# Router logits from the un-normed rows of the residual stream, with the norm folded into the router's matrix and bias

**Profile.** How to read it: one execution, slowest core, us unless ns; L and a number is a source line. 1 busy time by engine, 2 the same in 40 slices (tenths; PEclk the granted TensorE clock), 3 DMA queues, 4 the chain that set the end, 5 groups by cost and what they waited for, 6 DMA issues and landing times. The chain is left out here.

```text
span 2068.9 us, 26625 instructions
## 1 busy us (share of the span) xinstructions
PE 1721.9 (83%) x9184; PEld 875.8 (42%) x9185; DVE 689.8 (33%) x1235; ACT 438.6 (21%) x842; POOL 255.1 (12%) x369
## 2 busy tenths in 40 slices
PE   5999999899799789997638999999978889756560
PEld 2443344745345334443317446555444344333230
DVE  3404765743311111111124447775332111111115
ACT  3204453211001110111124125553101101101002
POOL 1002440311101000101023200000111000101001
PEclk9999999999899899999778999999989899977775
DMA  9887754420789999999972102001459999999994
GB/s 371 281 272 240 257 166 147 177 112 31 305 336 400 413 420 411 419 412 408 423 277 71 75 0 92 1 1 35 193 224 393 416 415 407 418 415 422 420 390 152
DMA packets 99608, 559.64 MB, mean 271 GB/s; under 512 B 17188, under 2 KB 37376, under 8 KB 59976
## 3 DMA queue, kind: packets, MB, share of 16 engines
q1 hardware_dynamic: 87152, 524.49, 63.7%
q0 software_dynamic: 7744, 20.98, 2.9%
q10 hardware_dynamic: 4632, 13.11, 1.7%
HBM read 522.88 MB, written 40.91 MB: 273 GB/s over the span
## 5 line engine op out<-in xcount | busy, mean ns | idle before, releaser
L2170 PE MATMUL exp_gps<-moew_wg,all_hT 128*64 128x512 f32 (+1 forms) x480 | 246.9, 640 | 51.8 <-DMA moew_wu<-in_moe_w_up 46.1
L2164 PE MATMUL exp_gps<-moew_wg,all_hT 128*32 128x256 f32 x1088 | 164.9, 471 | 124.5 <-DMA moew_wu<-in_moe_w_up 117.5
L2171 PE MATMUL exp_ups<-moew_wu,all_hT 128*64 128x512 f32 (+1 forms) x480 | 244.8, 635 | 0.0
L588 PE MATMUL abp_ps<-ab_w,all_hT 128*128 128x512 f32 x384 | 169.8, 597 | 0.6 <-PE abp_ps L592 0.3
L2164 PE MATMUL exp_ups<-moew_wu,all_hT 128*32 128x256 f32 x1088 | 164.8, 471 | 0.0
L2164 PEld LDWEIGHTS exp_gps<-moew_wg,all_hT 128*32 128x32 f32 x1088 | 73.5, 135 | 197.8 <-issue 171.8
L2170 PEld LDWEIGHTS exp_gps<-moew_wg,all_hT 128*64 128x64 f32 (+1 forms) x480 | 79.3, 171 | 179.5 <-issue 178.4
L2319 DVE TENSOR_TENSOR all_hT<-all_hT,exp_ups 64x512 f32<-64x512 f32 (+1 forms) x30 | 20.7, 690 | 371.3 <-ACT all_hT L2255 371.3
L2211 PE MATMUL exp_yps<-moew_wd,all_hT 128*64 128x512 f32 (+1 forms) x240 | 115.1, 596 | 0.6 <-DMA moew_wd<-in_moe_w_down 0.6
L2213 PE MATMUL exp_yps<-moew_wd,all_hT 128*64 128x512 f32 (+1 forms) x240 | 115.1, 596 | 0.0
L588 PEld LDWEIGHTS abp_ps<-ab_w,all_hT 128*128 128x128 f32 x384 | 71.4, 190 | 99.1 <-issue 97.5
(11 more groups left out here) (428 smaller groups left out, 2502.1 us busy)
## 6 DMA issues: line engine op xcount, KB each, us to landing
moew_wg<-in_moe_w_gate SPq DMA_DIRECT2D x64, 2048.0 KB
moew_wu<-in_moe_w_up SPq DMA_DIRECT2D x64, 2048.0 KB
moew_wd<-in_moe_w_down SPq DMA_DIRECT2D x64, 2048.0 KB, 39.2
all_X<-in_ada_w SPq DMA_DIRECT2D x40, 1024.0 KB, 8.2
ys<-abp_zero SPq DMA_DIRECT2D x32, 448.0 KB, 8.7
ab_w<-in_ab_w_in SPq DMA_DIRECT2D x6, 2048.0 KB, 9.4
ab_rows<-in_ada_w SPq DMA_DIRECT2D x6, 1024.0 KB, 16.0
ys<-abp_zero SPq DMA_DIRECT2D x11, 512.0 KB, 6.8
```

Source lines behind the costliest of these rows:

```text
L588: last = nc.tensor.matmul(ps[i % RB][:], hT[:, kk, what * P:(what + 1) * P], w[n % S][:, kk, :], start=(kk == 0), stop=(kk == KD - 1))
L2164: last = nc.tensor.matmul(bank[lo + j * Q:lo + (j + 1) * Q, 0:HC], x[:, k, 0:Q], wt[:, k, j * HC:(j + 1) * HC], start=(k == 0), stop=(k == ...
L2170: nc.tensor.matmul(gps[0:rows, :], x[:, k, 0:rows], w.g[q][:, k, :], start=(k == 0), stop=(k == KD - 1))
L2171: last = nc.tensor.matmul(ups[at:at + rows, :], x[:, k, 0:rows], w.u[q][:, k, :], start=(k == 0), stop=(k == KD - 1))
```

**Old kernel.**

| | us |
|---|---|
| time, median of 3 runs (2069.66 to 2071.59) | 2070.62 |
| span of the profiled execution | 2068.9 |
| PE busy | 1721.9 (83%) |
| DVE busy | 689.8 (33%) |
| ACT busy | 438.6 (21%) |
| POOL busy | 255.1 (12%) |

**Reference program.**

```python
def rmsnorm(x, g):
    y = xf * lax.rsqrt(jnp.mean(xf * xf, axis=-1, keepdims=True) + EPS)
    return (y * g.astype(jnp.float32)).astype(x.dtype)

def modulate(h, shift, scale):
    return h * (1.0 + scale) + shift

# in hier_moe(h, ...): h is modulate(rmsnorm(x, g), shift, scale), D_MODEL = 1024
group_p = jax.nn.softmax(hf @ group_w + group_b, axis=-1)                    # 4 groups
g_top, g_sel = lax.top_k(group_p, 1)
e_logits = (hf @ expert_w + expert_b).reshape(t_count, MOE_GROUPS, MOE_PER_GROUP)
```

**Modification.** The logits are computed from the transposed raw row of X. The router's matrix is multiplied by the columns of g(1+scale), once for each stream. The product of shift and router matrix is added to the router's bias, and the result for a tile is multiplied by the inverse root as it leaves PSUM. To get these, the shift, scale and gain vectors are loaded as rows of 128, turned into columns by one transpose behind the first tile's products, and each shift column is spread over 128 columns by VectorE, so that a product gives the bias in every partition. The normed rows are still made and stored for the experts, beside the logits. Each half of a row is transposed when that half of X is ready; the transposes of tile t-1 now stand between the two products of tile t. Of the last tile, the logits come first, and then VectorE makes both scale and shift of the normed row. The wait for the stored rows moves from the end of the stage to SP and GpSimd in the experts' stage. The same edits are made in `mla_output`, with one stream.

```diff
+        mods, layer, lo = self.c.mods, self.layer, self.sub * 3 * DM
+        for st in self.streams:
+            sp.dma_start(self.laid[2 * st * KD:(2 * st + 2) * KD, :],
+                         mods[st, layer, lo:lo + 2 * DM].rearrange("(k p) -> k p", p=P)).then_inc(self.laid_ready, 16)
...
+    def turn_columns(self, pe):
+
+        R = (2 * len(self.streams) + 1) * KD
+        pe.wait_ge(self.laid_ready, 16 * (len(self.streams) + 1))
+        self.nc.tensor.transpose(self.side[:, 0:R], self.laid[0:R, :], self.c.ident[0:R, 0:R]).then_inc(self.cols_tr, 1)
+
+    def router_columns(self, dve):
+
+        V, S = self.nc.vector, len(self.streams)
+        dve.wait_ge(self.cols_tr, 1)
+        V.tensor_copy(self.cols[:].rearrange("p a k -> p (a k)"), self.side[:, 0:(2 * S + 1) * KD]).then_inc(self.cols_set, 1)
+        dve.wait_ge(self.cols_set, 1)
+        for st in self.streams:
+            V.scalar_tensor_tensor(out=self.cols[:, 2 * st + 1, :], in0=self.cols[:, 2 * st + 1, :], scalar=1.0,
+                                   in1=self.cols[:, 2 * S, :], op0=ALU.add, op1=ALU.mult).then_inc(self.cols_set, 1)
+            V.tensor_copy(self.h[:, st, :].rearrange("p (k n) -> p k n", k=KD),
+                          self.cols[:, 2 * st, :, None].to_broadcast([P, KD, P])).then_inc(self.spread, 1)
+        dve.wait_ge(self.cols_set, 1 + S)
+        dve.wait_ge(self.rw_ready, 64)
+        for st in self.streams:
+            V.tensor_tensor(self.rws[:, st], self.rw[:], self.cols[:, 2 * st + 1, :, None].to_broadcast([P, KD, ROUTES]),
+                            ALU.mult).then_inc(self.rws_set, 1)
+
+    def shift_rows(self, pe):
+
+        S = len(self.streams)
+        pe.wait_ge(self.spread, S)
+        pe.wait_ge(self.rw_ready, 64)
+        for st in self.streams:
+            for k in range(KD):
+                last = self.nc.tensor.matmul(self.side[:, st * ROUTES:(st + 1) * ROUTES], self.h[:, st, k * P:(k + 1) * P],
+                                             self.rw[:, k, :], start=(k == 0), stop=(k == KD - 1))
+            last.then_inc(self.shift_done, 1)
+
+    def router_bias(self, dve):
+
+        S = len(self.streams)
+        dve.wait_ge(self.shift_done, S)
+        self.nc.vector.tensor_tensor(self.rbs[:], self.side[:, 0:S * ROUTES].rearrange("p (s n) -> p s n", s=S),
+                                     self.rb[:, None, :].to_broadcast([P, S, ROUTES]), ALU.add).then_inc(self.rws_set, 1)
+        dve.wait_ge(self.rws_set, S + 1)
+
     def logits(self, pe, t):
 
-        if t == 0:
-            pe.wait_ge(self.rw_ready, 64)
-        pe.wait_ge(self.ev_act, t + 1)
-        pe.wait_ge(self.ev_dve, t + 1)
-        for k in range(KD):
-            last = self.nc.tensor.matmul(self.lps[:, t, :], self.c.hT[:, k, t * P:(t + 1) * P], self.rw[:, k, :],
-                                         start=(k == 0), stop=(k == KD - 1))
+        st = self.stream(t)
+        pe.wait_ge(self.rws_set, len(self.streams))
+        if t >= 1:
+            pe.wait_ge(self.lg_out, t)
+        for half in range(2):
+            pe.wait_ge(self.ev_dve if half else self.ev_act, t + 1)
+            for k in range(4 * half, 4 * half + 4):
+                last = self.nc.tensor.matmul(self.lps[:, t, :], self.c.hT[:, k, t * P:(t + 1) * P], self.rws[:, st, k, :],
+                                             start=(k == 0), stop=(k == KD - 1))
         last.then_inc(self.lg_done, 1)
 
-    def logits_out(self, dve):
-
-        dve.wait_ge(self.rw_ready, 64)
-        dve.wait_ge(self.lg_done, self.T)
-        self.nc.vector.tensor_tensor(self.c.lg[:, 0:self.T, :], self.lps,
-                                     self.rb[:, None, :].to_broadcast([P, self.T, ROUTES]), ALU.add).then_inc(self.lg_out, 1)
+    def logits_out(self, dve, t):
+
+        dve.wait_ge(self.lg_done, t + 1)
+        self.nc.vector.scalar_tensor_tensor(out=self.c.lg[:, t, :], in0=self.lps[:, t, :], scalar=self.rstd[:, t:t + 1],
+                                            in1=self.rbs[:, self.stream(t), :], op0=ALU.mult, op1=ALU.add).then_inc(self.lg_out, 1)
 
     def store(self, sp):
 
-        if self.h_out is None:
-            return
         for t in range(self.T):
-            sp.wait_ge(self.h_done, t + 1)
+            sp.wait_ge(self.h_done, t + 1) if t + 1 < self.T else sp.wait_ge(self.last_h, 1)
             sp.dma_start(self.h_out[(self.t0 + t) * P:(self.t0 + t + 1) * P, :],
                          self.h[:, t % self.HB, :]).then_inc(self.h_stored[t % self.HB], 16)
-        for i in range(self.HB):
-            sp.wait_ge(self.h_stored[i], 16 * (self.T // self.HB))
 
...
-    def scale(self, dve, link, t):
-
-        self.inverse(dve, link, t)
-        st = 1 if self.t0 + t < CT else 0
+    def scale(self, dve, t):
+
         if t >= self.HB:
-            dve.wait_ge(self.tr_done, 2 * (t - self.HB) + 2)
-            if self.h_out is not None:
-                dve.wait_ge(self.h_stored[t % self.HB], 16 * (t // self.HB))
+            dve.wait_ge(self.h_stored[t % self.HB], 16 * (t // self.HB))
         self.nc.vector.scalar_tensor_tensor(out=self.h[:, t % self.HB, :], in0=self.c.X[:, self.t0 + t, :],
-                                            scalar=self.rstd[:, t:t + 1], in1=self.mb[:, st, 1, :],
+                                            scalar=self.rstd[:, t:t + 1], in1=self.mb[:, self.stream(t), 1, :],
                                             op0=ALU.mult, op1=ALU.mult).then_inc(self.scaled, 1)
 
-    def shift(self, pool, t):
-
-        st = 1 if self.t0 + t < CT else 0
-        pool.wait_ge(self.scaled, t + 1)
+    def shift(self, eng, add, t):
+
+        eng.wait_ge(self.scaled, t + 1)
         h = self.h[:, t % self.HB, :]
-        self.nc.gpsimd.tensor_add(h, h, self.mb[:, st, 0, :]).then_inc(self.h_done, 1)
-
-    def bank(self, t, half):
-        return self.tp[2 * (t % self.pairs) + half]
+        add(h, h, self.mb[:, self.stream(t), 0, :], ALU.add).then_inc(self.h_done if t + 1 < self.T else self.last_h, 1)
 
     def transpose(self, pe, t):
 
-        pe.wait_ge(self.h_done, t + 1)
         for half in range(2):
-            if t >= self.pairs:
-                pe.wait_ge(self.ev_dve if half else self.ev_act, t - self.pairs + 1)
+            self.x_half(pe, t, half)
+            if t >= 1:
+                pe.wait_ge(self.ev_dve if half else self.ev_act, t)
             for j in range(4):
                 k = 4 * half + j
-                last = self.nc.tensor.transpose(self.bank(t, half)[:, j, :], self.h[:, t % self.HB, k * P:(k + 1) * P],
+                last = self.nc.tensor.transpose(self.tp[half][:, j, :], self.c.X[:, self.t0 + t, k * P:(k + 1) * P],
                                                 self.c.ident[:])
             last.then_inc(self.tr_done, 1)
 
...
-            norm.first_half(act, NT - 1)
+                if t + 1 == NT:
+                    norm.first_half(act, t)
+                norm.square(act, t)
 
...
             dve.wait_ge(c.x_ready, 16 * NT)
             for t in range(NT):
                 if t >= 1:
-                    norm.scale(dve, link, t - 1)
-                add_gated(nc, dve, link, c, gate, t, 0, ps, tmp, mm, x_done)
+                    norm.inverse(dve, link, t - 1)
+                    norm.scale(dve, t - 1)
+                add_gated(nc, dve, link, c, gate, t, 0, ps, tmp, mm, x_done, 0)
                 if t >= 1:
                     norm.second_half(dve, t - 1)
-            norm.scale(dve, link, NT - 1)
+                add_gated(nc, dve, link, c, gate, t, 0, ps, tmp, mm, x_done, 1)
+                if t == 0:
+                    norm.router_columns(dve)
+                    norm.router_bias(dve)
+                if t >= 1:
+                    norm.logits_out(dve, t - 1)
             norm.second_half(dve, NT - 1)
-            norm.logits_out(dve)
+            norm.inverse(dve, link, NT - 1)
+            norm.logits_out(dve, NT - 1)
+            norm.scale(dve, NT - 1)
+            norm.shift(dve, V.tensor_tensor, NT - 1)
 
         @block.gpsimd
         def _(pool):
-            for t in range(NT):
-                norm.shift(pool, t)
+            for t in range(NT - 1):
+                norm.shift(pool, nc.gpsimd.tensor_tensor, t)
 
         @block.tensor
         def _(pe):
@@ -1122,26 +1168,26 @@
                     if n >= 4:
                         recurrent(n)
                     retained(n)
+                    if n % 2 == 0 and t >= 1:
+                        norm.transpose(pe, t - 1)
+                if t == 0:
+                    pe.wait_ge(tr_ev, NT)
+                    norm.turn_columns(pe)
+                    norm.shift_rows(pe)
                 if t >= 1:
-                    norm.transpose(pe, t - 1)
-                if t == 2:
-                    pe.wait_ge(tr_ev, NT)
-                if t >= 2:
-                    norm.logits(pe, t - 2)
-            norm.logits(pe, NT - 2)
+                    norm.logits(pe, t - 1)
             norm.transpose(pe, NT - 1)
```

(124 more changed lines are left out.)

**After the run.** Slower: a run takes 0.64% more time than it did.

With the change the kernel takes 2085.25 us (median of 6 runs, 2078.6 to 2088.36), beside 2071.11 us of the kernel before (2065.95 to 2074.91). The ratio is 1.0064, 95% interval 1.005 to 1.0077: 13.3 us slower, 10.4 to 15.9. The range ended at 2083.

A forecast was written before the change was run, and what follows sets the result against it. TensorE was taken to bound both output stages until the last product, then a chain through every engine. Layers add 5.4 and 3.5 us, loads perhaps about 1: together +9, damped a little to 2078.5 us, range 2072 to 2083.

The forecast's parts named there:

- The tail loses 6.2 us in each layer: Behind each output stage's last product: a new tail without GpSimd's shift and slow logits, estimated 8.6 us, 6.2 less per layer.
- TensorE waits 4.4 and 3.2 us in the first tile: First tile: TensorE waits for VectorE's gate, add and two spreads, about 4.4 us in layer 0, 3.2 in layer 1.
- The lowered clock costs 1.7 us in each layer: First tile, at the shift's products: 1.7 us added per layer for a clock lowered by the wait.
- The products themselves and the woven transposes: Shift's products 3.7 and 1.9 us; another tile's transposes and logits before the last product, 2.9 per layer; layer 0 saves 1.1.
- The two layers together add 5.4 and 3.5 us: Both output stages: sums of wait, shift's products with clock, extra tile and shorter tail, +5.4 in layer 0, +3.5 in layer 1.
- Behind the stages about 1 us is added, and the whole is damped to 7.9: Weights' loads waiting for the last stored row may add about 1 us; together +9, damped a little for what overlaps.

**Why the prediction was wrong.**

The main cause of the slowdown is the preparation behind the first tile's products. TensorE takes its instructions in order, and stands still for 2.92 us in layer 0 and 2.24 in layer 1 until VectorE has gated, added and spread the shift columns; then its granted clock falls from 1.00 to 0.50, in layer 0 from about 434 to 440.5 us. With the same work made earlier, where it hides behind the early products, the kernel took 2072.59 us instead of 2085.25, a ratio to the kernel before of 1.0008 instead of 1.0064. That recovers 11.6 of the 13.3 us, give or take 3.4. Added alone to the kernel before, the preparation cost 16.4 us.

**The direction was right, the time was not.** 2078.5 was forecast, with 2083 as the upper end; 2085.25 was measured. The cost of the preparation stood in the forecast; the step that failed is what it put behind the stages. The steps of the sum, one by one:

- **The tail loses 6.2 us in each layer: right.** It measured 6.3 us in layer 0 (16.05 to 9.77) and 6.2 in layer 1 (16.37 to 10.17). The logits of the last tile run at 1.95 us instead of 3.60, in a tail from which TensorE's wait of 2.44 us for GpSimd is gone. As a difference the step was right; the row itself was ready 8.0 us behind the last gate, not 8.6, and the stage's end took 0.5 us more behind it than before.
- **TensorE waits 4.4 and 3.2 us in the first tile: oversized.** It waited 2.92 and 2.24. The step took the spread at 1.17 us, from a two-input operation of the same width; the spread is a one-input copy from SBUF to SBUF and took 0.69. That is 0.96 of the 1.5 us in layer 0 and 0.48 of the 1.0 in layer 1; the rest is in the small steps, which ran closer together than allowed for. The Trainium skill, "VectorE: DVE Perf Modes", section "The perf-mode tier table (the rule you actually need)", puts f32 tensor_copy in SBUF one mode above tensor_tensor. The trace agrees: 0.69 us for the copy, 1.22 for a tensor_tensor of the same 1024 columns.
- **The lowered clock costs 1.7 us in each layer: right in layer 1, half in layer 0.** In layer 0 the shift's products took 5.3 us to the next product's start, against 3.5 with the wait gone, and the eight output products behind them 5.1 against 3.4: 3.5 us in all. In layer 1 the sixteen products behind the shift's took 8.65 us to the next group's start instead of 6.96, 1.7 us. In layer 0 the price had been read from one group of products, and the slow clock outlasted that group. The Trainium skill, "TensorE: Matmul & The Clock Gate", section "HAM oscillation — how this bites in real kernels", describes a kernel in which each group of products behind a wait for the DMA starts at the gated clock. The trace agrees that the clock falls around such a wait, but not that it is down at the start: it was still 1.00 from 432 to 433.5 us, when the shift's products had begun, and 0.50 from 434 to 440.5. Only with the preparation alone added was it 0.50 from their start.
- **The products themselves and the woven transposes: about right.** The shift's products cost 3.66 and 1.87 us at full clock, for 3.7 and 1.9. The transposes and logits that now stand ahead of the last product, less the old wait for GpSimd, were not timed by themselves; what the other terms leave of the stages is about 1.5 us in layer 0 and 2.9 in layer 1, for 1.8 and 2.9.
- **The two layers together add 5.4 and 3.5 us: close.** The stages measured +5.3 and +2.6. That layer 0 agrees so well is in part luck, since the wait, 1.5 us too long, and the clock, 1.8 us too short, nearly cancelled; in layer 1 only the wait was off.
- **Behind the stages about 1 us is added, and the whole is damped to 7.9: the step that failed.** Nothing was damped. In the profiled executions the way from the experts' stage to its first weight product grew by 1.3 us in layer 0 and 2.2 in layer 1, so that 5.3 + 2.6 + 1.3 + 2.2 = 11.4 us is placed, where the forecast ended at 7.9. The reason it gave, loads that wait for the last stored row, is not what the traces show. They do start late, 0.95 us behind the stage in layer 0 and 0.56 in layer 1. But with the preparation made earlier they start just as late, 0.96 and 0.57 us, and there the way grew by 0.3 and 1.1 us only. With the change the 1.3 us of layer 0 go with the products that build the experts' lists, which took 4.96 us instead of 2.87, at a lowered clock, and the 2.2 us of layer 1 with a first gather whose rows came 7.3 us after its start instead of 5.1. What lengthened these two stays open.

The last tile's normed row is a second, smaller cost, inside the stages. With its scale, its shift and its wait left out, and an older tile's rows stored in its place, the kernel took 2074.46 us, 9.5 less than with the change, give or take 4; but layer 1 then routes otherwise, so this is no clean price. The stages ended 3.0 and 2.9 us sooner, for 2.5 us of arithmetic each. With the preparation made earlier as well it took 2067.56 us, and there the row was worth 6.0 us, give or take 3, all of it in the two stages.

What is not placed: the rest of the 13.3 us, some 2. In the profiled pair the experts of layer 1 took 484.7 us after the change and 481.5 before, from the first product with an expert's weights to the last eviction of their output. With the preparation made earlier it was 482.2, and with the preparation alone added 483.2. So the kernel before has the shortest of these and the change the longest; whether that belongs to the change or to these single executions is open. The runs of the kernel before alone spread from 2065.03 to 2075.53. A range whose upper end lay 4.5 us above the forecast was too narrow for that spread on top of the errors of the sum.

**What to carry to other kernels.**

Work that is folded away from the end of a stage needs its constants made somewhere. If their making goes from TensorE to VectorE and back, in the middle of TensorE's dense stretch, price it as the wait, plus every group of products behind it that runs at the lowered clock, not only the first. Place it where TensorE still has other work and VectorE idles: here that moved the kernel from 1.0064 to 1.0008 with not one operation less. And when a chain's last item is no longer needed by the next step, look at what else waits for it: here the row was off the logits' path, but still closed the stage, and without it each stage ended 2.9 to 3.0 us sooner. A kernel that leaves a step out to price it can change the data, and with it the work behind: check the counts of the later instructions before the difference is read.

**What the runs showed of the hardware.**

- A wait of 2.9 us was followed by 5.5 to 7.0 us for the products of the shift in layer 0 in three executions (5.51, 5.62 and 7.04), and by 3.66 us without the wait. So the group took 1.8 to 3.4 us longer behind the wait.
- The six executions part cleanly. The three with the waits of 2.92 and 2.24 us have a stretch at a granted clock of 0.50 behind each of them, in both layers. The three without (the kernel before, and the change with the preparation made early, with and without the last row) stand at 1.00 in the same tiles of both layers.
- In routing, the products that build the experts' lists in layer 0 took 4.96 us with the change at a mean granted clock of 0.56 in that stretch, and 2.87 before, without the last row, without it and with the preparation made early, and with the preparation added to the kernel before. With the preparation made early, which ends the stage as the change does, they took 3.30 us and the list came 20.2 us into the stage, not 21.9, beside 19.8 before. So this fall of the clock isn't tied to the change's end of stage alone; what brought it stays open.
